# Gated delta rule: 8-row diagonal blocks of all chunks inverted together, matrices formed transposed, gates first

### What is the reference?

```python
gc = jnp.cumsum(g, axis=-1)
decay = jnp.exp(jnp.where(incl, gc[..., :, None] - gc[..., None, :], -jnp.inf))
kb = k * beta[..., None]
lower = jnp.einsum('bhctd,bhcsd->bhcts', kb, k) * decay * strict
rhs = jnp.concatenate([v * beta[..., None], kb * jnp.exp(gc)[..., None]], axis=-1)
sol = lax.linalg.triangular_solve(lower + jnp.eye(CHUNK, dtype=f32), rhs,
                                  left_side=True, lower=True, unit_diagonal=True)
u, w = jnp.split(sol, (GDN_DV,), axis=-1)
a_qk = jnp.einsum('bhctd,bhcsd->bhcts', q, k) * decay
def step(s, inp):
    qd, kd, uc, wc, aqk, dec = inp
    v_new = uc - jnp.einsum('bhld,bhdv->bhlv', wc, s)
    o = jnp.einsum('bhld,bhdv->bhlv', qd, s) + jnp.einsum('bhts,bhsv->bhtv', aqk, v_new)
    s = s * dec[..., None, None] + jnp.einsum('bhld,bhlv->bhdv', kd, v_new)
    return s, o
o = o * lax.rsqrt(jnp.mean(o * o, axis=-1, keepdims=True) + EPS) * norm_w.astype(f32)
o = o * jax.nn.silu(z.astype(f32).reshape(bsz, length, GDN_HEADS, GDN_DV))
```

### What does the change do?

The 8-row diagonal blocks of all four chunks and four heads of a half are cut out of k k^T, and their inverses are found together by seven steps of back substitution: one matmul with a picking matrix, one multiplication and one addition on VectorE per step. The levels then start at 3 instead of 1. The decay is made in transposed form, and q k^T is formed as k q^T, so that of the three transposes per chunk (`L'`, `qk'`, `T0'`) only one (`T0`) is left. The gate's four row products move ahead of the solve: two in front of the turning of q and k, two among the seven steps. The squares and the gating of each chunk's output follow its scan on GpSimd, the transposes of the gated output move into the next projection (second half: behind the row products of the stick-breaking part), beta moves into ScalarE's copy, and a third buffer set takes the place of one of five weight slots.

```diff
...
+BLOCK = 1 << FIRST
 
...
-def in_order(setup, level, scan, gate=lambda i: None):
-
-
-
-    for part in range(4):
-        setup(0, part)
+def in_order(setup, level, scan):
+
+
     for c in range(NT):
-        for l in range(1, LEVELS):
+        for l in range(FIRST, LEVELS):
             level(c, l, 0)
-            if c and l == 1:
-                scan(c - 1, 0)
+            if c and l < FIRST + 3:
+                scan(c - 1, l - FIRST)
             level(c, l, 1)
-            if c and l < 3:
-                scan(c - 1, l)
-            if c < NT - 1 and l > 2:
-                setup(c + 1, l - 3)
-    scan(NT - 1, 0)
-    gate(0)
-    for part in (1, 2):
+            if (c, l) == (0, FIRST):
+                setup(1, 1)
+            for at, part in ((FIRST, 0), (FIRST, 2), (FIRST + 1, 1)):
+                if c in (0, 2) and l == at + (c == 0):
+                    setup(2 + c // 2, part)
+    for part in range(3):
         scan(NT - 1, part)
-    for i in range(1, NT):
-        gate(i)
...
 
-        self.b = [k.at(8192 + 512 * j, 512, h=4) for j in range(4)] + [k.at(18432 + 512 * j, 512, h=4) for j in range(4)]
+        slot = lambda at: k.W6.slots[(CrossAttention.W_BLOCKS + Moe.W_BLOCKS + at) % WSLOTS].rearrange(
+            "p (j h t) -> p j h t", j=8, h=4)
+        self.sets = [[k.at(8192 + 512 * j, 512, h=4) for j in range(4)] + [k.at(18432 + 512 * j, 512, h=4) for j in range(4)],
+                     [slot(0)[:, j, :, :] for j in range(8)], [slot(2)[:, j, :, :] for j in range(8)]]
...
+        self.picks = slot(0).rearrange("p j h t -> p (j h t)")[:, 0:BLOCK * P].rearrange(
+            "p (i b n) -> p i b n", i=BLOCK, b=P // BLOCK)
+        self.zrows = lambda i: self.mixT[:, 4:8, i * P:(i + 1) * P]
...
-            in_order(*(lambda c, *part, f=f: f(pe, hf, c, *part) for f in (self.pe_setup, self.pe_level, self.pe_scan)),
-                     lambda i: self.rows(pe, w, i))
-            self.pe_gate(pe, hf)
+            self.pe_blocks(pe, hf, w)
+            in_order(*(lambda c, *part, f=f: f(pe, hf, c, *part) for f in (self.pe_setup, self.pe_level, self.pe_scan)))
...
+    def pe_blocks(self, pe, hf, w):
+
+        k = self.k
+        assert k.A.filled == self.A(hf, "gate", 0)
+        self.rows(pe, w, 0)
+        self.rows(pe, w, 1)
+        for x, scaled in ((self.qtok, (self.qscaled, 4 * hf + 4)), (self.ktok, (self.kscaled, 8 * hf + 4))):
+            pe.wait_ge(*scaled)
             for h in range(4):
                 self.four(pe, k.A, lambda out, i: pe.transpose(out, x[:, i, h * P:(h + 1) * P], k.c("ident")))
+
+        n = 16 * BLOCK
+        assert k.A.filled == self.A(hf, "block decay", 0)
+        bank, free = k.A.fill()
+        pe.wait_ge(k.A.free, free)
+        pe.wait_ge(self.seg, 5 * hf + 1)
+        pe.matmul(bank[:, 0:n], k.c("block_slower"), self.block_in[:, 0:n], start=True, stop=True)
+        pe.matmul(bank[:, n:2 * n], k.c("block"), self.block_in[:, n:2 * n], start=True, stop=True).then_inc(k.A.full, 1)
+        self.pe_setup(pe, hf, 0, 0)
+        pe.wait_ge(k.A.free, self.stored_a(hf, "turned back", 7))
+        for c in range(NT):
+            tok = slice(c * P, (c + 1) * P)
+            self.four(pe, k.R, lambda out, h: pe.matmul(out, self.kT[:, h, tok], self.kT[:, h, tok], start=True,
+                                                        stop=True), self.R(hf, "block kk", c))
+        self.pe_setup(pe, hf, 0, 1)
+
+        def step(s):
+            if s >= BLOCK - 1:
+                return
+            i = BLOCK - 1 - s
+            bank, free = k.R.fill()
+            pe.wait_ge(k.R.free, free)
+            if s == 0:
+                pe.wait_ge(self.small_in, 2 * hf + 1)
+                pe.wait_ge(k.A.free, self.stored_a(hf, "gate", 0))
+            else:
+                pe.wait_ge(self.steps, (BLOCK - 1) * hf + s)
+            pick = self.picks[:, i, :, :].rearrange("p b n -> p (b n)")
+            pe.matmul(bank[:, 0:16 * (BLOCK - i)].rearrange("p (x n) -> p x n", x=16), pick,
+                      self.inverse.rearrange("p (x n) -> p x n", x=16)[:, :, i:BLOCK], start=True,
+                      stop=True).then_inc(k.R.full, 1)
+
+        assert k.A.filled == self.A(hf, "gate", 2) and k.R.filled == self.R(hf, "step", BLOCK - 1)
+        self.rows(pe, w, 2, step)
+        self.rows(pe, w, 3, lambda c: step(KD + c))
+        k.W.owed += 1
+        self.pe_setup(pe, hf, 0, 2)
+        self.pe_setup(pe, hf, 1, 0)
+        self.pe_setup(pe, hf, 1, 2)
 
...
                                                         stop=True), self.R(hf, "kk", c))
-            self.four(pe, k.R, lambda out, h: pe.matmul(out, self.qT[:, h, tok], self.kT[:, h, tok], start=True,
-                                                        stop=True), self.R(hf, "qk", c))
-        elif part == 2:
-            pe.wait_ge(k.R.free, self.stored_r(hf, "qk", c))
-            self.four(pe, k.A, lambda out, h: pe.transpose(out, b[0][:, h, :], k.c("ident")), self.A(hf, "L'", c))
-            self.four(pe, k.A, lambda out, h: pe.transpose(out, b[2][:, h, :], k.c("ident")), self.A(hf, "qk'", c))
+            self.four(pe, k.R, lambda out, h: pe.matmul(out, self.kT[:, h, tok], self.qT[:, h, tok], start=True,
+                                                        stop=True), self.R(hf, "kq", c))
         else:
             pe.wait_ge(self.tinit, n + 1)
-            self.four(pe, k.A, lambda out, h: pe.transpose(out, b[6][:, h, :], k.c("ident")), self.A(hf, "T0'", c))
+            self.four(pe, k.A, lambda out, h: pe.transpose(out, b[7][:, h, :], k.c("ident")), self.A(hf, "T0", c))
 
...
+        self.pe_gate(pe, 1)
+        pe.wait_ge(k.R.free, k.R.all())
         for n in range(2):
             self.stick.pe(pe, n)
...
+    def act_blocks(self, act, hf):
+        k = self.k
+        if hf:
+            act.wait_ge(self.done, 4)
+            act.wait_ge(self.gatedz, self.gatedz0 + 4)
+        picked = k.c("ident").rearrange("p (b i) -> p i b", i=BLOCK).unsqueeze(3)
+        act.activation(self.picks, picked.broadcast_to([P, BLOCK, P // BLOCK, BLOCK]), ACT.Copy)
+        self.act_store(act, self.sets[2][5], ACT.Silu)
+        self.act_store(act, self.sets[2][6], ACT.Silu)
         for x in (self.qT, self.kT):
             for h in range(4):
...
+        act.wait_ge(k.A.full, full)
+        act.activation(self.block_decay[:, 0:n], bank[:, 0:n], ACT.Exp)
+        act.activation(self.block_decay[:, n:2 * n], bank[:, n:2 * n], ACT.Copy).then_inc(k.A.free, 1)
+        self.act_setup(act, hf, 0, 0)
+        self.act_store(act, self.zrows(2), ACT.Silu)
+        self.act_store(act, self.zrows(3), ACT.Silu)
+        self.act_setup(act, hf, 0, 2)
+        self.act_setup(act, hf, 1, 0)
+        self.act_setup(act, hf, 1, 2)
...
                 act.wait_ge(self.k.A.full, full)
-                heads = slice(2 * two, 2 * two + 2)
-                act.activation(self.buffers(c)[0][:, heads, :], bank.rearrange("p (h t) -> p h t", h=4)[:, heads, :],
-                               ACT.Copy).then_inc(self.k.A.free, 1)
+                for h in (2 * two, 2 * two + 1):
+                    ins = act.activation(self.buffers(c)[0][:, h, :], bank[:, h * P:(h + 1) * P], ACT.Copy,
+                                         scale=self.beta[:, c, 4 * hf + h:4 * hf + h + 1])
+                ins.then_inc(self.k.A.free, 1)
...
+    def dve_blocks(self, dve, hf):
+        k, link = self.k, self.k.dlink
+        heads = lambda x: x.rearrange("p (h t) -> p h t", h=4)
+        for c in range(NT):
+            bank, full = k.R.empty()
+            dve.wait_ge(k.R.full, full)
+            dve.tensor_tensor(heads(self.block_kk), heads(bank), over_heads(k.c("block")), ALU.mult).then_inc(k.R.free, 1)
+            dve.wait_ge(k.R.free, k.R.stored(k.R.emptied))
+            link(dve.tensor_reduce(self.ksmall[:, c, :, :],
+                                   self.block_kk.rearrange("p (h b i) -> p h i b", h=4, i=BLOCK), AX.X, ALU.add))
+        self.dve_setup(dve, hf, 0, 1)
+        dve.wait_ge(self.small_in, 2 * hf + 2)
+        decay, _ = self.small_parts(self.block_decay)
+        link(dve.scalar_tensor_tensor(self.nsmall, self.ksmall, -1.0, decay, ALU.mult, ALU.mult))
+        inverse = self.inverse.rearrange("p (x n) -> p x n", x=16)
+        factors = self.nsmall.rearrange("p c h n -> p (c h) n")
+        for i in reversed(range(1, BLOCK)):
+            n = BLOCK - i
+            bank, full = k.R.empty()
+            dve.wait_ge(k.R.full, full)
+            x = self.product[:, 0:16 * n].rearrange("p (x n) -> p x n", x=16)
+            dve.tensor_tensor(x, bank[:, 0:16 * n].rearrange("p (x n) -> p x n", x=16),
+                              factors[:, :, i:i + 1].broadcast_to([P, 16, n]), ALU.mult).then_inc(k.R.free, 1)
+            dve.wait_ge(k.R.free, k.R.stored(k.R.emptied))
+            dve.tensor_tensor(inverse[:, :, i:BLOCK], inverse[:, :, i:BLOCK], x, ALU.add).then_inc(self.steps, 1)
```

(210 more changed lines are left out.)

106 lines of the change are left out of this document (45 added, 61 removed).

### What does the profiler show before the change?

The page is one execution under the profiler, slowest core; times in us unless marked ns, Lnnn a source line. Parts: engine busy times, 40 slices in busy tenths (PEclk is TensorE's granted clock), DMA queues, the critical chain, the costliest instruction groups (busy, mean ns, idle before and its releaser), DMA issues.

```text
span 2592.8 us, 27187 instructions
## 1 busy us (share of the span) xinstructions
PE 2433.6 (94%) x10416; PEld 1352.6 (52%) x10416; DVE 1099.4 (42%) x1817; ACT 535.5 (21%) x1068; POOL 238.2 (9%) x185
## 2 busy tenths in 40 slices
PE   7999899997999999988899799989899889999997
PEld 3444448743444444444874487655485444444443
DVE  2234754644333333345543554466355533333333
ACT  1121301112111111133221322075002111111112
POOL 0004300001000000002531353000000100000000
PEclk9999999998999999999999899999999999999998
DMA  5210104114999999830001001102131369999994
GB/s 218 97 65 33 76 38 162 65 65 185 418 418 417 417 418 418 352 130 33 1 33 65 33 1 36 62 1 114 67 128 37 125 252 418 418 411 417 417 418 202
DMA packets 35712, 498.14 MB, mean 192 GB/s; under 512 B 3888, under 2 KB 3888, under 8 KB 5808
## 3 DMA queue, kind: packets, MB, share of 16 engines
q1 hardware_dynamic: 34944, 494.40, 46.4%
q0 software_dynamic: 688, 2.62, 0.3%
HBM read 494.91 MB, written 2.10 MB: 192 GB/s over the span
## 4 chain that ended last, share of the span: by engine, by line
PE 88%; DVE 6%; ACT 3%; issue 2%; POOL 1%; DMA 0%; DVEq 0%; ACTq 0%; POOLq 0%
PE bank L1203 17%; PE bank L409 9%; PE bank L1222 9%; PE bank L1746 6%; PE bank L2326 6%; PE bank L639 6%; PE bank L1149 5%; PE bank L2410 5%; PE bank L2336 3%; PE bank L1237 2%; PE bank L1238 2%; PE bank L777 2%; PE bank L532 2%; PE bank L1798 1%; PE bank L1163 1%
## 5 line engine op out<-in xcount | busy, mean ns | idle before, releaser
L1203 PE MATMUL bank<-weights,arena 128*64 128x512 f32 x2048 | 445.0, 592 | 1.6 <-DVE arena L1250 1.6
L1203 PEld LDWEIGHTS bank<-weights,arena 128*64 128x64 f32 x2048 | 146.1, 137 | 294.1 <-issue 292.0
L1222 PE MATMUL bank<-weights,arena 128*64 128x512 f32 x1024 | 233.4, 598 | 0.0
L409 PE MATMUL bank<-weights,arena 128*128 128x512 f32 x480 | 210.9, 600 | 5.1 <-DVE arena L2047 3.0
L1269 DVE TENSOR_TENSOR h<-h,bank 128x512 f32<-128x512 f32 x256 | 174.9, 688 | 62.2 <-PE bank L1238 58.2
L1258 DVE TENSOR_TENSOR arena<-arena,bank 128x512 f32<-128x512 f32 x32 | 22.0, 688 | 375.1 <-PE bank L1203 375.1
L2326 PE MATMUL bank<-arena,weights 128*128 128x512 f32 x384 | 168.6, 593 | 0.0
L1746 PE MATMUL bank<-arena,weights 128*128 128x512 f32 x384 | 167.2, 593 | 1.2 <-DVE arena L349 1.2
L409 PEld LDWEIGHTS bank<-weights,arena 128*128 128x128 f32 x480 | 92.1, 193 | 120.5 <-issue 116.3
L1222 PEld LDWEIGHTS bank<-weights,arena 128*64 128x64 f32 x1024 | 67.8, 136 | 127.2 <-issue 127.2
L1746 PEld LDWEIGHTS bank<-arena,weights 128*128 128x128 f32 x384 | 71.9, 190 | 87.9 <-issue 86.5
(11 more groups left out here) (429 smaller groups left out, 3337.6 us busy)
## 6 DMA issues: line engine op xcount, KB each, us to landing
weights<-in_moe_w_gate SPq DMA_DIRECT2D x64, 2048.0 KB, 11.8
weights<-in_moe_w_up SPq DMA_DIRECT2D x64, 2048.0 KB, 15.5
weights<-in_moe_w_down SPq DMA_DIRECT2D x64, 2048.0 KB, 10.9
weights<-in_od_w_in SPq DMA_DIRECT2D x11, 2048.0 KB, 8.5
weights<-in_ev_w_in SPq DMA_DIRECT2D x8, 2048.0 KB, 18.3
weights<-in_xa_wk SPq DMA_DIRECT2D x4, 2048.0 KB, 10.8
weights<-in_xa_wq SPq DMA_DIRECT2D x4, 2048.0 KB, 12.9
weights<-in_xa_wv SPq DMA_DIRECT2D x4, 2048.0 KB, 15.3
```

The source lines that it names most:

```text
L409: mm = pe.matmul(bank, left[:, j, a * P:(a + 1) * P], right(j), start=j == 0, stop=j == self.half - 1)
L1203: mm = pe.matmul(bank[e * CAP:(e + 1) * CAP, :], self.xsT[:, c, e * CAP:(e + 1) * CAP], wt[:, c, :], start=c == 0, stop=c == KD - 1)
L1222: mm = pe.matmul(k.banks[4 + n][e * CAP:(e + 1) * CAP, :], self.hT[:, m, e * CAP:(e + 1) * CAP], wt[:, m, n * 512:(n + 1) * 512], start=m ...
```

### How fast was the old version?

| | |
|---|---|
| time, median of 3 runs | 2596.6 us (2593.74 to 2599.45) |
| profiled execution, time | 2594.84 us |
| its span | 2592.8 us |
| granted TensorE clock, mean of the span | 0.973 |
| TensorE matmuls busy | 2433.6 us (94%) |
| VectorE busy | 1099.4 us (42%) |
| ScalarE busy | 535.5 us (21%) |
| GpSimd busy | 238.2 us (9%) |
| chain of waits, TensorE's share | 88% |

### What was predicted before the run?

TensorE was taken to bound the kernel where the change acts. Per half, 38 us gained less 16 us of added work and waits left 22 us, 44 us in all: 2553 us, range 2532 to 2575.

### What happened to the run time?

Run time went down by 1.0%.

The kernel after takes 2570.31 us (median of 4 runs, 2568.78 to 2571.76) against 2596.35 us before (median of 4 runs): ratio 0.9899, 95% interval 0.9882 to 0.9916. It is 26 us faster. The forecast was 2553 us, 44 us less; the measured time is 17 us above it.

The account below looks back on a forecast made before the run.

Parts of the forecast that it names:

- the step of the prediction that priced a level at 2.92 us: Levels, per half: two levels of each of four chunks removed, 8 levels at 2.92 us, 23.4 us taken off.
- The idle setup: Setup ahead of the levels, per half: the moved row products cover the 7.6 us that TensorE stands idle.
- the sum: Whole kernel: 38 us gained less 16 us of costs per half, net 22 us, 44 us in all.
- the 6 us that the sum had for the solve's waits: Solve, per half: seven round trips to VectorE, with its block sums ahead of them, estimated at 6 us of waiting.
- The step that failed: GpSimd's place in the order: Last scan's exposed waits, and GpSimd's square and gating ahead of its next level mask: 5 us per half by estimate.
- The term that was too large: the transposes: Per half: eight groups of transposes fall away, 7.1 us, priced by four 128x128 products taking 0.89 us.
- The way in which it could have ended slower: The 32 levels left: bound by GpSimd mask and ScalarE copy at 4.78 us, giving back 60 us, 2613 us; slower 0.03.

### Why was the prediction right about the direction and 17 us too fast?

The forecast was 44 us less, 2553 us, in a range of 2532 to 2575 us; measured were 26 us less, 2570.3 us.

**Where the 26 us come from.** TensorE was the bound before and stays it, and the change takes matmuls away: two of six doubling levels per chunk, and two of three sets of transposes. With one level per chunk put back (diagonal blocks of 4 rows instead of 8) the first half's levels took 94.5 instead of 82.8 us, 11.7 us for four levels, 2.92 each. The whole kernel took 16.8 us more, less than twice 11.7, as four steps fewer saved 1.3 us there and the stick-breaking stage behind took 5.6 us less. This is the main cause of the gain, and the step of the prediction that priced a level at 2.92 us held. At that price the sixteen levels that the change takes away in both halves are 47 us, an estimate; the 26 us are what the waits and losses below leave of it.

**The idle setup.** The prediction said that the gate's row products would cover the 7.6 us that TensorE stood in front of the levels. They do: the first 20.3 us of the setup are busy throughout. A new wait of 5.1 us opens behind, near the 6 us that the sum had for the solve's waits, but in another place: VectorE cuts out and sums the diagonal blocks (four pairs of 0.69 and 1.07 us), sets up the first chunk and only then lets the second step start; the 8.5 us of steps behind it ran at a granted clock of 0.73. The seven steps themselves are cheap: with four of them fewer the time ahead of the levels fell by 1.3 us in the first half.

**The step that failed: GpSimd's place in the order.** The prediction put the waits of the last scan, and of the square and gating now ahead of GpSimd's next mask, at 5 us per half together. The last scan's waits are 2.3 us; the second alone cost 10.5 us in the first half: with the square and gating moved behind the masks, and nothing else changed, the levels took 73.1 instead of 83.6 us and the kernel 2548.5 instead of 2570.3 us. TensorE's waits for the mask are only 5.8 of those 10.5 us; 4.2 us are the lower granted clock (0.94 instead of 1.00 over the stretch), which the sum had left out. The Trainium skill, in TensorE: Matmul & The Clock Gate, under The HAM clock gate, says that the throttled state is the default and activity releases it; the trace agrees, as the same matmul records took 72.3 us of busy time with the waits and 68.2 without.

**The term that was missing: the fifth weight slot.** The third buffer set takes a weight slot, and the prediction gave that no price. In the kernel after, the last block of the output projection comes late, VectorE waits for it in order in the middle of the stick-breaking products, and TensorE waits for VectorE. With VectorE's sums over that block moved to the end of the stick-breaking part, the kernel took 2564.2 us, 6.1 less. The slot alone, taken from the kernel before, brings the same wait but cost only 2.0 us in that stretch (2598.3 us in all, no clear difference from before), and the granted clock held at 1.00 behind it; in the kernel after it fell to 0.86.

**The term that was too large: the transposes.** The prediction priced each of the eight groups of transposes that fall away at the 0.89 us of four products, 7.1 us per half. In the kernel before, by the chain of waits, L2396 and L2398 are four products each and L2402 is four transposes:

```profile
1280.83 0.89 PE bank L2396 x8
1281.72 0.89 PE bank L2398 x8
...
1285.61 0.44 PE bank L2402 x4
```

At this rate the eight groups are 3.5 us per half, half of what was taken off. A gain that no term had stands against it. The 32 transposes that turn q and k ahead of the solve, first before, then after:

```profile
1218.56 3.62 PE L2381 MATMUL bank<-consts,arena 128*128 128x128 f32 x16
1224.07 3.32 PE L2381 MATMUL bank<-consts,arena 128*128 128x128 f32 x16 [1.89 <-DVE arena L2743]
```

```profile
1233.40 3.66 PE L2407 MATMUL bank<-consts,arena 128*128 128x128 f32 x32
```

Before, they ran at a mean granted clock of 0.52; after, behind two row products, at 1.00. Those row products pay part of it back: they take 16.2 us at a mean clock of 0.85, against 13.7 at the 6.87 us that one takes at a granted clock of 1.00.

**The sum.** The two waits are worth 21.8 and 6.1 us, measured one at a time; they were not tried together. The sum had 10 us, over both halves, for the first of them and the last scan together. Less these, they come to 18 us, about the 17 that were missing. That this closes is in part luck, as the transposes' 7 us too much and the gains and losses through the clock, which no term had, happen to cancel; these were not separated by a run.

**The way in which it could have ended slower** was that the levels left would be bound by GpSimd's mask and ScalarE's longer copy throughout, at 4.78 us each. That pace was misread. In the 4.78 us between the two levels of the kernel before, TensorE did not wait for GpSimd; it did eight products of a chunk's setup, 1.8 us, between the parts of a level and was busy for 4.71 us (the columns are the times of the stretch, then busy time of TensorE, its weight loads, VectorE, ScalarE and GpSimd, granted clock and DMA):

```profile
1278.81:1283.59 4.78, 4.71 (x41) 4.54 (x41) 3.98 (x8) 0.77 (x3) 2.92 (x3) 1.00 0.00 0
```

So the estimate of 60 us lost had no row behind it. Where nothing stands in between, a level still takes 2.94 us in the kernel after; GpSimd holds TensorE up only at the three places in each half where other work of its own is queued ahead of the mask.

### What carries over to other kernels?

When work moves to an engine that looks idle (GpSimd, 7% busy here), look at what stands behind it in that engine's order: here a square that waited for a late result held up the mask behind it, and TensorE paid for it twice, in the wait and in the granted clock. A 128x512 product took 1.27 us on GpSimd and 0.69 on VectorE. The Trainium skill, in GPSIMD Engine Reference, section Engine selection, gives two-input element work on GpSimd as about twice as slow as on VectorE; these two durations agree. And when a buffer is taken from a weight ring, find the last block that the ring was keeping ahead and who waits for it first.

### What did the runs show of the hardware?

A lower granted clock cost nearly as much as the waits ahead of it: 5.8 us of waits in the first half's levels came with 4.2 us more of busy time for the same matmuls, and both went when the waits did. The late load of the output projection's last block made TensorE stand for 1.2 us in the kernel before with a weight slot less, and for 2.2 us in the kernel after. Behind these stands the granted clock was 1.00 in the one and 0.86 in the other, and the stick-breaking products and attention took 2.0 and 6.8 us more than in the kernel before. Four 128x128 float32 transposes took 0.44 us at a granted clock of 1.00, and four products of that size 0.89 us.
